# Softmax head by head, roots through the logarithm in one attention, and another order in a second one

## The chip, the core and the metric

The kernel runs on one core of one Trainium2 chip. It is one program for a whole network block pair: 512 tokens, 1024 features, float32 in and out. The metric is the device time of one execution in microseconds. The kernel before took 3534.41 us (median of 3 runs, 3533.99 to 3534.45).

The core has a matrix engine (TensorE, PE in the rows, its weight loads PEld), a vector engine (VectorE, DVE), an engine for pointwise functions (ScalarE, ACT), GpSimd (POOL) and a queue engine for transfers (SP). Each takes its instructions in a fixed order and stops at one that waits on a semaphore. ScalarE evaluates a function from a table set that must be active; where the next function is in another set, an ACT_TABLE_LOAD stands ahead of it.

## The reference, cut to what matters

One first block and then two layers of a second kind run in sequence. All attentions have 512 queries in four blocks of 128 rows.

```python
def rms_norm(x, g):
    y = xf * lax.rsqrt(jnp.mean(xf * xf, axis=-1, keepdims=True) + EPS)
    return y * g

# first block: three attentions over one input
oa = diff_attention(aq, ak, av, lam, bias_a)      # softmax(s0) - lam * softmax(s1), then @ v
ob = banded_attention(bq, bk, bv, bias_b, 128, sinks)
oc = nsa_attention(cq, kc, vc, ksel, ..., gates)  # three gated softmaxes
# each of the two layers after it
ya = chunked_relpos_attention(qa, ka, va, gq, gk, rel_bias)
yb = multiscale_pool(ub, w_pool, pool_scale)
yc = forgetting_attention(qc, kc, vc, gq, gk, f_lin + forget_bias)   # cumsum(log_sigmoid(f))
```

Queries and keys of every attention are normed by `rms_norm` over 64 features, so each pair of heads needs a reciprocal square root of a mean of squares for every token.

## The kernel before, in words

All matrix products of the weights are made of three float32r products (high and low halves, L1196 to L1198), 128 columns by 512 tokens. `plan` writes one list of steps, ORDER; every engine walks through that list and issues its own part of each step. So the order on each engine is written out by hand.

Attention works in duos: two heads for one block of 128 queries (`Duo`). A duo goes through these steps: `score` (two pairs of products on PE, L1269 or L1273, into PSUM banks 0 and 1; `minima` on DVE, L1669, adds the bias, negates and takes the row minimum of each half), `exp` (ScalarE, L1426, both halves, with row sums), `prob` (DVE makes the reciprocals of the sums, L1680 or L1690; ScalarE scales the rows, L1441; in the first attention L1435, L1437 and one DVE product L1684), `turn` (PE transposes the scaled rows, L1286), `copy` (ScalarE, L1456, from PSUM to pt_sb), `pv` (PE, L1311 or L1306). Semaphores row_min, exps and inverses count duos: each is raised once, after the second half.

`attend` puts these steps in a row of beats, for five kinds of attention: att_a, att_b and att_c in the first block, att_a2 and att_c2 in each layer. `scores(j)` issues duo j+2, `turns` and `copy` duo j+1, `products` duo j. `weave` lays dense products of other weights between the beats, by the weight of each beat. In att_b the beats are scores and products; turns and copy; exps; scale.

A normed group of queries or keys is a `Root`: ScalarE squares the product (L1399), PE sums over the 64 rows into bank 4 (L1255), ScalarE takes the square root (L1407), DVE the reciprocal in two halves (L1629), and DVE multiplies (`root_out`, L1645, r or k in the rows). The steps qsum, qinv and qfin of a root stand two, three and four pairs of chunks behind its dense group. att_a, att_b and each att_a2 have such groups among their dense work; in an att_a2 there are eight, beside the pool branch and the forget gate (`forget`: Abs, Exp, Ln on ScalarE, L1474 to L1478, then four operations on DVE, L1812 to L1818).

Dense groups of the mixed stages share few PSUM banks (att_a2 two, 6 and 7); a bank of a root's group is free only after `root_out`.

Of the kernel before, what the change touches and what calls it, by code (L numbers as in the profile page):

```python
# [31 lines left out]
PARTS = 2  # L32
# [31 lines left out]
HELD = {}  # L64
# [19 lines left out]
def take(bank):  # L84

    return HELD.get(bank)
# [124 lines left out]
class Root:  # L211
# [3 lines left out]
    dest: tuple  # L215
    src: object
    n: int = 0
    sum_before: tuple = None
    out: int = 0


def new_root(what, gain, dest, src):
    q = Root(what, gain, dest, src, tick("qk_squared"))
    for name in ("qk_summed", "qk_rooted", "qk_out"):
        assert tick(name) == q.n
    tick("qk_inverse", PARTS)
# [24 lines left out]
def normed(key, what, gain, dest, ring=BARE_RING):  # L251
    def after(g):
        q = new_root(what, gain, dest, g)
        READY[dest] = q.n
        HELD[g.bank] = ("qk_out", q.n)
    return dense("normed", key, after, ring=ring)
# [244 lines left out]
def attend(kind, layer):  # L501
# [6 lines left out]
    def scores(j):  # L508
        if j + 2 < n:
            u = duos[j + 2]  # L510
            u.n = tick("scores")
            for name in ("row_min", "exps", "inverses", "probs", "transposed", "pt_copied", "pv"):
                assert tick(name) == u.n
            u.s_before = [take(b) for b in SCORE_BANKS]
            HELD[SCORE_BANKS[0]] = HELD[SCORE_BANKS[1]] = ("probs" if kind == "att_a" else "row_min", u.n)
            u.need = max(READY[(Q_AT[kind], u.pair)], READY[keys_of(u)])
            if kind == "att_c":
                u.inv_before = take(SUM_BANK)
            put("score", u)
            if u.last:  # L520
                load_bias(u.bias.n + 2, u.n)
                masks.append([2, u.bias.n + 2])

    def turns(j):
# [304 lines left out]
def layer(l, m):  # L829
# [13 lines left out]
    q = [normed((l, "qc", i), "query", (l, 2), ("r2", i), ring) for i in range(4)]  # L843
    k = [normed((l, "kc", i), "key", (l, 3), ("r2", 4 + i), ring) for i in range(4)]
# [5 lines left out]
    for g in groups:  # L850
# [6 lines left out]
        if g in u:  # L857
            shifts, product = steps[u.index(g)]
            chain += shifts + [product]
    jobs += chain  # L860
    weave("att_a2", l, jobs)
    ring = MIX_RINGS["att_c2"]
    weave("att_c2", l, merge((l + 1, 1), "br_b", "set", ring) + merge((l + 1, 0), "br_a", "mid", ring))
# [122 lines left out]
def build(nc, x_in, weights, ada, first_small, layer_small, biases, lam_in, c_in, consts, out):  # L986
    ctx = ExitStack()
    with ctx:
# [383 lines left out]
        def _(act):  # L1372
# [30 lines left out]
            def root(q):  # L1403
                E.wait_ge("qk_summed", q.n)
                if q.n > 2:
                    E.wait_ge("qk_out", q.n - 2)
                fn(rs_t[:, q.n % 2, :], bank(SUM_BANK), ACT.Sqrt, **root_of(q.what)).then_inc(sem["qk_rooted"], 1)  # L1407

            def plain(g, dest):
                E.wait_at(g.done)  # L1410
# [7 lines left out]
            def exps(u):  # L1418

                w = u.width + sink_of(u)  # L1420
                E.wait_ge("row_min", u.n)
                for half in TWO:
                    s, r = s_sb[:, u.at + half, 0:w], u.at + half

                    to = bank(SCORE_BANKS[1], w) if u.kind == "att_a" and half else s
                    ins = fn(to, s, ACT.Exp, scale=-1.0, bias=row_min[:, r:r + 1], accum_out=row_sum[:, r:r + 1])  # L1426
                ins.then_inc(sem["exps"], 1)

            def prob(u):

                r, o = u.at, sink_of(u)
                E.wait_ge("inverses", u.n)
                factor = row_scale if u.kind == "att_c" else row_inv
                if u.kind == "att_a":
                    fn(row_scale[:, r + 1:r + 2], row_inv[:, r + 1:r + 2], ACT.Copy, scale=neg_lam[:])  # L1435
                    s = s_sb[:, r, 0:u.width]
                    fn(s, s, ACT.Copy, scale=factor[:, r:r + 1]).then_inc(sem["first_map"], 1)  # L1437
                    return
                for half in TWO:
                    s = s_sb[:, r + half, o:o + u.width]  # L1440
                    ins = fn(s, s, ACT.Copy, scale=factor[:, r + half:r + half + 1])  # L1441
                ins.then_inc(sem["probs"], 1)
# [39 lines left out]
            for step in ORDER:  # L1482
# [123 lines left out]
        def _(dve):  # L1606
# [17 lines left out]

            def inverse(q, part):
                w = S // PARTS
                r = rs_t[:, q.n % 2, part * w:(part + 1) * w]
                E.wait_ge("qk_rooted", q.n)
                v.reciprocal(r, r).then_inc(sem["qk_inverse"], 1)  # L1629

            def root_out(q):
                r = rs_t[:, q.n % 2, :]
                E.wait_ge("qk_inverse", PARTS * q.n)
# [14 lines left out]
            def minima(u):  # L1648
# [8 lines left out]
                if o:  # L1657
                    sinks = small[:, SM["sinks"] + 2 * u.pair:SM["sinks"] + 2 * u.pair + 2]
                    v.tensor_copy(s_sb[:, r:r + 2, 0:1], sinks.unsqueeze(2)).then_inc(sem["dve_chain"], 1)
                E.wait_ge("scores", u.n)  # L1660
                for half in TWO:
                    s = s_sb[:, r + half, o:]
# [3 lines left out]
                    else:  # L1666
# [5 lines left out]
                    if o and half == 0:  # L1672
                        E.settle()
                ins.then_inc(sem["row_min"], 1)

            def inverses(u):
                r = u.at
                E.wait_ge("exps", u.n)
                if u.kind != "att_c":
                    v.reciprocal(row_inv[:, r:r + 2], row_sum[:, r:r + 2]).then_inc(sem["inverses"], 1)  # L1680
                    if u.kind == "att_a":
                        E.wait_ge("first_map", u.n)
                        s, w = s_sb[:, r, 0:u.width], u.width
                        v.scalar_tensor_tensor(s, bank(SCORE_BANKS[1], w), row_scale[:, r + 1:r + 2], s, ALU.mult,  # L1684
                                               ALU.add).then_inc(sem["probs"], 1)
                    return

                E.wait_at(u.inv_before)
                inv = bank(SUM_BANK)[:, r:r + 2]
                v.reciprocal(inv, row_sum[:, r:r + 2]).then_inc(sem["dve_chain"], 1)  # L1690
                E.settle()
                c = 6 * u.pair + {"cmp": 0, "sel": 1, "win": 2}[u.br]
                gate = gates[:, u.i, c:c + 4:3]
                if u.br == "cmp" and u.i == 0:

                    v.scalar_tensor_tensor(row_scale[:, r:r + 2], inv, col(cst, CS["valid"]), gate, ALU.mult, ALU.mult)\
                        .then_inc(sem["inverses"], 1)
                    return
                v.tensor_tensor(row_scale[:, r:r + 2], inv, gate, ALU.mult).then_inc(sem["inverses"], 1)

            def cmp_gather(kv):
                E.wait_ge("plain_out", READY["k5", 3 + kv])
# [362 lines left out]
```

## Time and profile before

| | |
|---|---|
| median of 3 runs | 3534.41 us |
| the profiled execution | 3532.03 us, its span 3530.2 us |
| PE busy | 3413.2 us (97%) |
| PEld, DVE, ACT, POOL busy | 2741.6, 1196.1, 897.0, 2373.0 us |
| mean granted TensorE clock | 0.989 |
| ACT_TABLE_LOAD before L1407 / before L1426 | 30 / 36 |

The span has these mixed stages, read from the first to the last score product: att_a from 96.5 us, att_b from 232.4 us, att_c from about 330 us, an att_a2 from 1464.4 us and an att_c2 from about 1573 us, and the second layer's from 2720.6 and 2829 us. Everywhere else only dense products run on PE. PE's busy time counts a product also while it runs at the lower clock, so the granted clock of a stage is read beside it: 1.00 stands for 2.4 GHz and 0.50 for 1.2 GHz.

### The profile page before, as it was taken

The page shows a single profiled execution, that of the slowest core. Times are in us where ns is not written, and L with a number is a line of the kernel's source. Part 1 is how long each engine was busy: PE and PEld are TensorE (multiplying, and loading weights), DVE is VectorE, ACT ScalarE, POOL GpSimd, SP SyncE. Part 2 cuts the span into 40 slices and gives each one's busy share as a digit, 9 for nine tenths or more (in the row PEclk, how much of TensorE's full clock was granted, in tenths as well). Part 3 has the DMA queues.
Part 4 walks back from the last instruction along what each step waited for, and adds up shares of the span by engine and source line. Part 5 has one row for each costly group of instructions (what it writes and reads, how often), then busy time and mean ns, then how long its engine had stood idle before and what let it go on. Part 6 is the DMA issues. An engine that isn't in the chain of part 4 may idle for free.

```text
span 3530.2 us, 42234 instructions
## 1 busy us (share of the span) xinstructions
PE 3413.2 (97%) x17034; PEld 2741.6 (78%) x17034; DVE 1196.1 (34%) x2322; ACT 897.0 (25%) x1858; POOL 2373.0 (67%) x1242
## 2 busy tenths in 40 slices
PE   8878999999999999989999999999999899999999
PEld 6655777988898888657779888888887577788887
DVE  6554232433443234552223111332244531231111
ACT  2656552211120102354312000210012543221000
POOL 7514546787778776635677877687775546678775
PEclk9999999999999999999999999999999999999999
DMA  4212223354535442212233322254432222233232
GB/s 141 67 60 81 71 65 102 139 178 167 188 128 203 170 166 95 72 51 75 86 106 98 100 96 94 80 221 167 174 118 73 66 63 87 81 99 102 96 98 75
DMA packets 104771, 388.07 MB, mean 110 GB/s; under 512 B 12017, under 2 KB 12401, under 8 KB 98433
## 3 DMA queue, kind: packets, MB, share of 16 engines
q1 hardware_dynamic: 88272, 292.76, 25.5%
q10 hardware_dynamic: 16304, 92.62, 6.9%
q8 instruction: 135, 2.21, 0.3%
q14 instruction: 60, 0.48, 0.0%
HBM read 383.20 MB, written 2.13 MB: 109 GB/s over the span
## 4 chain that ended last, share of the span: by engine, by line
PE 89%; DVE 5%; ACT 4%; issue 1%; ACTq 0%; DVEq 0%
PE psum L1196 28%; PE psum L1198 27%; PE psum L1197 27%; PE psum L1269 2%; DVE rs_t L1629 2%; PE psum L1311 2%; PE psum L1286 2%; PE psum L1255 1%; DVE s_sb L1669 1%; ACT s_sb L1426 1%; ACT rs_t L1407 0%; ACT L1407 0%; ACT s_sb L1441 0%; ACT L1426 0%; DVE r L1645 0%
## 5 line engine op out<-in xcount | busy, mean ns | idle before, releaser
L1164 POOL TENSOR_TENSOR w_hi<-raw,ones 128x1024 fp32r<-128x1024 f32 (+2 forms) x593 | 1041.1, 1756 | 1000.0 <-PE psum L1198 992.1
L1167 POOL TENSOR_TENSOR w_lo<-raw,w_hi 128x1024 fp32r<-128x1024 f32 (+2 forms) x593 | 1317.8, 2222 | 46.6
L1196 PE MATMUL psum<-h_hi,w_hi 128*128 128x512 f32 (+2 forms) x2912 | 1141.5, 392 | 33.3 <-DVE r L1645 23.3
L1198 PE MATMUL psum<-h_hi,w_lo 128*128 128x512 f32 (+2 forms) x2912 | 1107.0, 380 | 0.0
L1197 PE MATMUL psum<-h_lo,w_hi 128*128 128x512 f32 (+2 forms) x2912 | 1106.5, 380 | 0.0
L1196 PEld LDWEIGHTS psum<-h_hi,w_hi 128*128 128x128 f32 (+1 forms) x2912 | 550.3, 189 | 170.6 <-issue 33.7
L1198 PEld LDWEIGHTS psum<-h_hi,w_lo 128*128 128x128 f32 (+1 forms) x2912 | 550.6, 189 | 106.2
L1197 PEld LDWEIGHTS psum<-h_lo,w_hi 128*128 128x128 f32 (+1 forms) x2912 | 551.2, 189 | 101.0 <-issue 6.7
L1196 PE MATMUL psum<-a_hi,w_hi 128*128 128x512 f32 (+1 forms) x1064 | 392.5, 369 | 0.0
L1197 PE MATMUL psum<-a_lo,w_hi 128*128 128x512 f32 (+1 forms) x1064 | 391.8, 368 | 0.0
L1198 PE MATMUL psum<-a_hi,w_lo 128*128 128x512 f32 (+1 forms) x1064 | 391.8, 368 | 0.0
L1894 DVE TENSOR_TENSOR psum<-g_sb,psum 128x512 f32<-128x512 f32 x120 | 83.5, 696 | 734.1 <-PE psum L1198 641.3
L1571 ACT ACTIVATE g_sb<-psum 128x512 f32<-128x512 f32 x120 | 71.7, 598 | 919.0 <-PE psum L1198 832.5
L1629 DVE RECIPROCAL rs_t<-rs_t 128x256 f32<-128x256 f32 x110 | 187.2, 1732 | 139.5 <-ACT rs_t L1407 139.4
L1197 PEld LDWEIGHTS psum<-a_lo,w_hi 128*128 128x128 f32 x1064 | 200.6, 189 | 33.6
L1196 PEld LDWEIGHTS psum<-a_hi,w_hi 128*128 128x128 f32 x1064 | 200.6, 189 | 33.5
L1198 PEld LDWEIGHTS psum<-a_hi,w_lo 128*128 128x128 f32 x1064 | 200.6, 188 | 33.2
L1903 DVE SCALAR_TENSOR_TENSOR x<-psum,res,x 128x512 f32<-128x512 f32 (+1 forms) x132 | 88.4, 670 | 357.4 <-PE psum L1198 357.4
L1578 ACT ACTIVATE a_hi<-psum 128x512 fp32r<-128x512 f32 x120 | 71.8, 598 | 494.4 <-DVE psum L1894 494.4
L1669 DVE CUSTOM_DVE_ANT_0 s_sb<-psum,bias_t 128x128 f32<-128x128 f32 (+3 forms) x224 | 100.5, 486 | 227.6 <-PE psum L1269 154.6
L1426 ACT ACTIVATE s_sb<-s_sb,row_min 128x128 f32<-128x128 f32 (+6 forms) x272 | 140.3, 517 | 146.9 <-DVE row_min L1669 143.6
L1759 DVE CUSTOM_DVE_ANT_0 ada_t<-ada_t,psum 128x1024 f32<-128x1024 f32 x144 | 167.7, 1214 | 0.0
(191 smaller groups left out, 3273.8 us busy)
## 6 DMA issues: line engine op xcount, KB each, us to landing
raw<-weights_dram SPq DMA_DIRECT2D x487, 512.0 KB, 3.4
ada_t<-ada_dram ACTq DMA_DIRECT2D x48, 1536.0 KB, 7.1
raw<-weights_dram SPq DMA_DIRECT2D x76, 256.0 KB, 2.7
raw<-weights_dram SPq DMA_DIRECT2D x32, 384.0 KB, 3.0
bias_t<-biases_dram ACTq DMA_DIRECT2D x36, 256.0 KB, 3.0
bias_t<-cum_dram ACTq DMA_DIRECT2D x16, 256.0 KB, 4.0
out_dram<-x SPq DMA_DIRECT2D x8, 256.0 KB, 2.0
raw<-weights_dram SPq DMA_DIRECT2D x4, 408.0 KB, 3.1
```

Of the source, the lines that this page charges most:

```text
L1164: nc.gpsimd.tensor_tensor(high, piece, ones[:, 0:1].to_broadcast([P, n]), ALU.mult)\
L1167: nc.gpsimd.tensor_tensor(w_lo[:, p % NR, 0:n], piece, high.bitcast(F32), ALU.subtract)\
L1196: mm(dst, lh, rh, start=first, stop=False)
L1197: mm(dst, lh, rl, start=False, stop=False)
L1198: return mm(dst, ll, rh, start=False, stop=last)
L1426: ins = fn(to, s, ACT.Exp, scale=-1.0, bias=row_min[:, r:r + 1], accum_out=row_sum[:, r:r + 1])
L1578: fn(a_hi[:, slot, :], bank(g.bank), ACT.Copy).then_inc(sem["act_hi"], 1)
L1629: v.reciprocal(r, r).then_inc(sem["qk_inverse"], 1)
L1669: ins = v.tensor_tensor_reduce(out=s[:, 0:w], in0=bank(SCORE_BANKS[half], w), in1=tile, scale=-1.0, scalar=sinks[:, half:half + 1] if o el ...
L1759: ins = v.tensor_tensor_reduce(out=part, in0=part, in1=c_bcast, scale=1.0, scalar=0.0, op0=ALU.mult, op1=ALU.add, accum_out=mod_raw[:, l, ...
L1894: v.tensor_tensor(bank(g.bank), g_sb[:, n % 2, :], bank(g.bank), ALU.mult)\
L1903: v.scalar_tensor_tensor(x[:, d, cs], bank(g.bank)[:, cs], res_of(which, d), x[:, d, cs], ALU.mult, ALU.add).then_inc(sem["x_added"], 1)
```

## The change

Three things change.

- Each half of a duo has its own count in row_min, exps and inverses. ScalarE takes the first half's exponential when the first minimum is there, DVE takes the first reciprocal when the first exponential is there, and ScalarE scales the first half when its reciprocal is there. In att_a the scaling of the first half comes ahead of the small product with lambda (row_scale). Each reciprocal (and in att_c each product with the gate) is now two instructions of one column. `load_bias` still waits for the second minimum.
- In each att_a2 the eight roots go through `exp(-0.5 * ln(mean))`, which is then refined once by `r * (1.5 - 0.5 * mean * r * r)`: on ScalarE Identity (mean in place, with epsilon), Ln, Exp and Square, on DVE two products. All of it lies in the steps qsum and qinv, where square root and reciprocals were. A step "tables" ahead of the stage loads a table set that holds both Ln and Exp.
- In att_b the beats become scores and products; exps; turns and copy; scale, as in att_c.

```diff
-def new_root(what, gain, dest, src):
+def new_root(what, gain, dest, src, logs=False):
...
+            for name in ("row_min", "exps", "inverses"):
+                assert tick(name, 2) == 2 * u.n
...
-        if kind == "att_b":
-            out += [(lambda j=j: (scores(j), products(j)), w), (lambda j=j: (turns(j), copy(j)), w),
-                    (lambda j=j: (exps(j), low(j)), w), (lambda j=j: scale(j), w)]
-        elif kind == "att_a":
+        if kind == "att_a":
...
-        elif kind in ("att_c", "att_c2"):
+        elif kind in ("att_b", "att_c", "att_c2"):
             out += [(lambda j=j: (scores(j), products(j)), w), (lambda j=j: (exps(j), low(j)), w),
                     (lambda j=j: (turns(j), copy(j)), w), (lambda j=j: scale(j), w)]
...
+                fn(mean, mean, ACT.Identity, **root_of(q.what)).then_inc(sem["act_chain"], 1)
+                E.settle()
+                fn(r, mean, ACT.Ln).then_inc(sem["act_chain"], 1)
+                E.settle()
+                fn(r, r, ACT.Exp, scale=-0.5).then_inc(sem["act_chain"], 1)
+                E.settle()
+                E.wait_ge("qk_out", q.n - 1)
+                fn(rs_t[:, (q.n + 1) % 2, :], r, ACT.Square).then_inc(sem["qk_squares"], 1)
...
-                E.wait_ge("row_min", u.n)
                 for half in TWO:
+                    E.wait_ge("row_min", 2 * u.n - 1 + half)
...
+                elif what == "tables":
+                    act.preload_act_table_set("natural_log_exp_and_others")
...
+                if q.logs and part == 0:
+                    E.wait_ge("qk_squares", q.squares)
+                    v.scalar_tensor_tensor(mean, mean, -0.5, rs_t[:, (q.n + 1) % 2, :], ALU.mult, ALU.mult)\
+                        .then_inc(sem["dve_chain"], 1)
+                    E.settle()
+                elif q.logs:
+                    v.scalar_tensor_tensor(r, mean, 1.5, r, ALU.add, ALU.mult).then_inc(sem["qk_rooted"], 1)
...
+                for half in TWO:
+                    E.wait_ge("exps", 2 * u.n - 1 + half)
+                    total, at = row_sum[:, r + half:r + half + 1], r + half
+                    if u.kind != "att_c":
+                        v.reciprocal(row_inv[:, at:at + 1], total).then_inc(sem["inverses"], 1)
+                        continue
```

ScalarE early in att_b, before (pt_sb is the copy, s_sb with row_inv the scaling, rs_t a root):

```order
L1441 ACTIVATE s_sb<-s_sb,row_inv 128x256 x2
L1456 ACTIVATE pt_sb<-psum 128x2x256
L1426 ACTIVATE s_sb,row_sum<-s_sb,row_min 128x257 x2
L1399 ACTIVATE sq_t<-psum 128x512
L1441 ACTIVATE s_sb<-s_sb,row_inv 128x256 x2
L1469 DMA bias_t<-biases_dram 128x512 x2
L1407 ACT_TABLE_LOAD
L1407 ACTIVATE rs_t<-psum,eps_t 128x512
L1456 ACTIVATE pt_sb<-psum 128x2x256
L1426 ACT_TABLE_LOAD
```

and now:

```order
L1463 ACTIVATE s_sb<-s_sb,row_inv 128x256 x2
L1445 ACTIVATE s_sb,row_sum<-s_sb,row_min 128x257 x2
L1478 ACTIVATE pt_sb<-psum 128x2x256
L1405 ACTIVATE sq_t<-psum 128x512
L1463 ACTIVATE s_sb<-s_sb,row_inv 128x256 x2
L1491 DMA bias_t<-biases_dram 128x512 x2
L1415 ACT_TABLE_LOAD
L1415 ACTIVATE rs_t<-psum,eps_t 128x512
L1445 ACT_TABLE_LOAD
L1445 ACTIVATE s_sb,row_sum<-s_sb,row_min 128x257 x2
L1478 ACTIVATE pt_sb<-psum 128x2x256
```

The exponentials of a duo moved ahead of the copy of the duo before it, behind a root too; the two table loads of a root in this stage are still there.

ScalarE in an att_a2 around its first root, before (f_t is the forget gate, r the pool branch's input):

```order
L1426 ACTIVATE s_sb,row_sum<-s_sb,row_min 128x256 x2
L1407 ACT_TABLE_LOAD
L1407 ACTIVATE rs_t<-psum,eps_t 128x512
L1456 ACTIVATE pt_sb<-psum 128x1024
L1441 ACTIVATE s_sb<-s_sb,row_inv 128x256 x2
L1469 DMA bias_t<-biases_dram 128x512 x2
L1416 ACTIVATE r_51<-psum 128x512
L1426 ACT_TABLE_LOAD
L1426 ACTIVATE s_sb,row_sum<-s_sb,row_min 128x384 x2
L1474 ACTIVATE f_t<-f_t 8x512
L1476 ACTIVATE f_t<-f_t 8x512
L1478 ACT_TABLE_LOAD
```

and now:

```order
L1445 ACTIVATE s_sb,row_sum<-s_sb,row_min 128x256 x2
L1419 ACTIVATE psum<-psum,eps_t 128x512
L1421 ACTIVATE rs_t<-psum 128x512
L1423 ACTIVATE rs_t<-rs_t 128x512
L1426 ACTIVATE rs_t<-rs_t 128x512
L1478 ACTIVATE pt_sb<-psum 128x1024
L1463 ACTIVATE s_sb<-s_sb,row_inv 128x256 x2
L1491 DMA bias_t<-biases_dram 128x512 x2
L1435 ACTIVATE r_51<-psum 128x512
L1445 ACTIVATE s_sb,row_sum<-s_sb,row_min 128x384 x2
L1496 ACTIVATE f_t<-f_t 8x512
L1498 ACTIVATE f_t<-f_t 8x512
```

Four dependent instructions stand where a load and a square root were, ahead of the same copy and scaling; the loads before the exponentials and before Ln are gone. The whole program has 84 table loads before and 54 now. On PE only four transposes of att_b move, each behind a piece of dense work that followed it.

## Rows read from the trace of the kernel before

**Rows 1.** Busy time by stage: stretch, length, PE, PEld, DVE, ACT, POOL, PEclk, DMA share, GB/s
```profile
96.50:232.40 135.90, 113.83 (x521) 82.98 (x520) 68.01 (x130) 83.20 (x170) 53.51 (x35) 0.94 0.21 66
232.40:302.00 69.60, 50.80 (x316) 31.87 (x316) 38.25 (x106) 43.96 (x105) 23.73 (x19) 0.88 0.28 94
...
330.00:547.00 217.00, 213.70 (x1298) 152.37 (x1298) 66.51 (x309) 120.84 (x344) 101.50 (x66) 0.99 0.20 63
1464.40:1573.00 108.60, 95.10 (x457) 62.89 (x456) 55.68 (x103) 59.70 (x112) 60.11 (x31) 0.94 0.21 72
```
**Rows 2.** Waits in att_a, 96.5 to 232.4: us in total, times, longest
```profile
PE psum L1269 <- DVE s_sb L1684: 16.0, 10, 5.7
```
**Rows 3.** Waits in att_b, 232.4 to 330
```profile
PE psum L1286 <- ACT s_sb L1441: 11.3, 9, 2.9
```
**Rows 4.** Waits in the first att_a2, 1464.4 to 1573
```profile
PE psum L1196 <- DVE r L1645: 7.0, 2, 6.2
PE psum L1286 <- ACT s_sb L1441: 4.5, 1, 4.5
```
**Rows 5.** Groups by line: out<-in, shapes, count, busy us, mean ns, idle before
```profile
L1629 DVE RECIPROCAL rs_t<-rs_t 128x256 f32<-128x256 f32 x110 | 187.2, 1732 | 139.5 <-ACT rs_t L1407 139.4
...
L1407 ACT ACT_TABLE_LOAD x30 | 38.5, 1283 | 4.3 <-DVE row_min L1669 3.6 <-issue 0.2
L1407 ACT ACTIVATE rs_t<-psum,eps_t 128x512 f32<-128x512 f32 x55 | 37.9, 688 | 66.4 <-PE psum L1255 66.2
L1743 DVE SCALAR_TENSOR_TENSOR psum<-sig_t,psum 128x512 f32<-128x512 f32 x48 | 33.4, 696 | 231.5 <-PE psum L1198 231.5
...
L1476 ACT ACTIVATE f_t<-f_t 8x512 f32<-8x512 f32 x2 | 1.3, 632 | 0.1
```
**Rows 6.** Timeline of one duo in att_a: start, us, engine, line, idle before and releaser
```profile
197.54 0.55 DVE L1669 CUSTOM_DVE_ANT_0 s_sb<-psum,bias_t 128x384 f32<-128x384 f32 x1
...
198.13 0.62 ACT L1426 ACTIVATE s_sb<-s_sb,row_min 128x384 f32<-128x384 f32 x1 [3.14 <-DVE row_min L1669]
...
201.90 0.49 ACT L1456 ACTIVATE pt_sb<-psum 128x384 f32<-128x384 f32 x1 [2.46 <-PE psum L1306]
```
**Rows 7.** Timeline of one duo behind a root in att_b
```profile
258.01 0.91 ACT L1441 ACTIVATE s_sb<-s_sb,row_inv 128x256 f32<-128x256 f32 x2 [0.23 <-DVE row_inv L1680]
258.97 0.66 PE L1286 MATMUL psum<-cst,s_sb 128*128 128x128 f32 x4 [1.83 <-ACT s_sb L1441]
...
259.66 0.60 ACT L1456 ACTIVATE pt_sb<-psum 128x512 f32<-128x512 f32 x1 [0.75 <-PE psum L1286]
```
**Rows 8.** Timeline of the forget gate in the first att_a2
```profile
1488.84 1.28 ACT L1426 ACT_TABLE_LOAD   x1
...
1492.71 1.28 ACT L1478 ACT_TABLE_LOAD   x1
...
1494.66 0.42 DVE L1812 TENSOR_SCALAR f_t<-f_t 8x512 f32<-8x512 f32 x1 [5.25 <-ACT f_t L1478]
...
1499.89 1.54 PE L1286 MATMUL psum<-cst,s_sb 128*128 128x128 f32 x6 [4.50 <-ACT s_sb L1441]
```
**Rows 9.** Busy time around that wait and behind a shorter one (columns as in the first group)
```profile
1495.40:1499.90 4.50, 0.01 (x1) 0.01 (x1) 4.20 (x10) 1.18 (x3) 4.35 (x2) 0.75 0.36 117
1499.90:1505.10 5.20, 5.20 (x16) 3.67 (x16) 3.13 (x5) 4.29 (x7) 2.47 (x3) 0.56 0.02 3
...
1532.20:1537.00 4.80, 4.80 (x21) 3.36 (x22) 1.19 (x5) 1.38 (x3) 2.14 (x1) 1.00 0.02 6
```
**Rows 10.** Timeline of the third root's scaling and of the turns that need it, first att_a2
```profile
1524.55 1.32 ACT L1441 ACTIVATE s_sb<-s_sb,row_inv 128x512 f32<-128x512 f32 x2
...
1527.16 1.04 PE L1286 MATMUL psum<-cst,s_sb 128*128 128x128 f32 x8
```
**Rows 11.** Timeline of the fifth root in the first att_a2
```profile
1558.62 1.02 PE L1255 MATMUL psum<-sq_t,cst 128*128 128x512 f32 x2
...
1559.52 1.28 ACT L1407 ACT_TABLE_LOAD   x1
```

More of the change, by code:

```diff
@@ L217 @@
     n: int = 0
+    logs: bool = False
     sum_before: tuple = None
+    inverses: int = 0
+    squares: int = 0
     out: int = 0
-def new_root(what, gain, dest, src):
-    q = Root(what, gain, dest, src, tick("qk_squared"))
+def new_root(what, gain, dest, src, logs=False):
+    q = Root(what, gain, dest, src, tick("qk_squared"), logs)
     for name in ("qk_summed", "qk_rooted", "qk_out"):
         assert tick(name) == q.n
-    tick("qk_inverse", PARTS)
+    if logs:
+        q.squares = tick("qk_squares")
+    else:
+        q.inverses = tick("qk_inverse", PARTS)
     put("qsq", q)
@@ L248, in new_root, with normed @@
     return q
-def normed(key, what, gain, dest, ring=BARE_RING):
+def normed(key, what, gain, dest, ring=BARE_RING, logs=False):
     def after(g):
-        q = new_root(what, gain, dest, g)
+        q = new_root(what, gain, dest, g, logs)
         READY[dest] = q.n
@@ L511, in scores @@
             u.n = tick("scores")
-            for name in ("row_min", "exps", "inverses", "probs", "transposed", "pt_copied", "pv"):
+            for name in ("probs", "transposed", "pt_copied", "pv"):
                 assert tick(name) == u.n
+            for name in ("row_min", "exps", "inverses"):
+                assert tick(name, 2) == 2 * u.n
             u.s_before = [take(b) for b in SCORE_BANKS]
-            HELD[SCORE_BANKS[0]] = HELD[SCORE_BANKS[1]] = ("probs" if kind == "att_a" else "row_min", u.n)
+            HELD[SCORE_BANKS[0]] = HELD[SCORE_BANKS[1]] = ("probs", u.n) if kind == "att_a" else ("row_min", 2 * u.n)
             u.need = max(READY[(Q_AT[kind], u.pair)], READY[keys_of(u)])
@@ L842, in layer @@
     f = plain((l, "f"), ("f",), ring, width=8)
-    q = [normed((l, "qc", i), "query", (l, 2), ("r2", i), ring) for i in range(4)]
-    k = [normed((l, "kc", i), "key", (l, 3), ("r2", 4 + i), ring) for i in range(4)]
+    q = [normed((l, "qc", i), "query", (l, 2), ("r2", i), ring, True) for i in range(4)]
+    k = [normed((l, "kc", i), "key", (l, 3), ("r2", 4 + i), ring, True) for i in range(4)]
     steps = [pool_steps(g, ring) for g in range(4)]
@@ L1406, in root @@
                     E.wait_ge("qk_out", q.n - 2)
-                fn(rs_t[:, q.n % 2, :], bank(SUM_BANK), ACT.Sqrt, **root_of(q.what)).then_inc(sem["qk_rooted"], 1)
+                r, mean = rs_t[:, q.n % 2, :], bank(SUM_BANK)
+                if not q.logs:
+                    fn(r, mean, ACT.Sqrt, **root_of(q.what)).then_inc(sem["qk_rooted"], 1)
+                    return
+                fn(mean, mean, ACT.Identity, **root_of(q.what)).then_inc(sem["act_chain"], 1)
[6 more added lines that the diff above has]
+                fn(rs_t[:, (q.n + 1) % 2, :], r, ACT.Square).then_inc(sem["qk_squares"], 1)
             def plain(g, dest):
@@ L1626, in inverse @@
                 w = S // PARTS
[L1627 to L1629 removed]
+                r, mean = rs_t[:, q.n % 2, :], bank(SUM_BANK)
+                if q.logs and part == 0:
[5 more added lines that the diff above has]
+                    v.scalar_tensor_tensor(r, mean, 1.5, r, ALU.add, ALU.mult).then_inc(sem["qk_rooted"], 1)
+                    E.wait_ge("qk_rooted", q.n)
+                else:
+                    r = rs_t[:, q.n % 2, part * w:(part + 1) * w]
+                    E.wait_ge("qk_rooted", q.n)
+                    v.reciprocal(r, r).then_inc(sem["qk_inverse"], 1)
             def root_out(q):
                 r = rs_t[:, q.n % 2, :]
[L1633 removed]
+                E.wait_ge("qk_inverse", q.inverses)
                 E.wait_ge("prep_loaded", 32)
@@ L1671, in minima @@
                                                  op1=ALU.min, accum_out=row_min[:, r + half:r + half + 1])
-                    if o and half == 0:
-                        E.settle()
-                ins.then_inc(sem["row_min"], 1)
+                    ins.then_inc(sem["row_min"], 1)
             def inverses(u):
                 r = u.at
[L1678 to L1698, printed above, removed]
@@ L1699, in inverses @@
-                v.tensor_tensor(row_scale[:, r:r + 2], inv, gate, ALU.mult).then_inc(sem["inverses"], 1)
+                if u.kind == "att_c":
+                    E.wait_at(u.inv_before)
+                for half in TWO:
[4 more added lines that the diff above has]
+                        continue
+                    inv = bank(SUM_BANK)[:, at:at + 1]
+                    v.reciprocal(inv, total).then_inc(sem["dve_chain"], 1)
+                    E.settle()
+                    c = 6 * u.pair + {"cmp": 0, "sel": 1, "win": 2}[u.br] + 3 * half
+                    gate, factor = gates[:, u.i, c:c + 1], row_scale[:, at:at + 1]
+                    if u.br == "cmp" and u.i == 0:
+                        v.scalar_tensor_tensor(factor, inv, col(cst, CS["valid"]), gate, ALU.mult, ALU.mult)\
+                            .then_inc(sem["inverses"], 1)
+                        continue
+                    v.tensor_tensor(factor, inv, gate, ALU.mult).then_inc(sem["inverses"], 1)
@@ L1701, in cmp_gather @@
+                if u.kind == "att_a":
+                    E.wait_ge("first_map", u.n)
+                    s, w = s_sb[:, r, 0:u.width], u.width
+                    v.scalar_tensor_tensor(s, bank(SCORE_BANKS[1], w), row_scale[:, r + 1:r + 2], s, ALU.mult,
+                                           ALU.add).then_inc(sem["probs"], 1)
             def cmp_gather(kv):
```

15 lines of the change are left out of this document (10 added, 5 removed).

## The prediction

> **What bounds the kernel now.** I read the busy time by stage first. The reader should compare each stage's length with PE's busy time and with PEclk. In the stretch of 217 us that is nearly all of att_c, PE works for 213.7 us at 0.99 of its clock [rows 1]: nothing on another engine can give much there. In att_a, att_b and the first att_a2 PE is idle for 22.1, 18.8 and 13.5 us and the clock is at 0.94, 0.88 and 0.94 [rows 1]. Only there can an attention that comes earlier move the end, since PE goes through one list and the stages follow each other.
>
> Second, the waits of PE by stage. In att_a the score products wait 16.0 us in 10 places for DVE's last product of the duo before [rows 2]. In att_b the turns wait 11.3 us in 9 places for ScalarE's scaling [rows 3]. In the first att_a2 there are two kinds: dense products wait 7.0 us for a root's output, 6.2 of it in one place, and one turn waits 4.5 us for the scaling [rows 4]. The second layer's att_a2 has the same steps, so each of its terms counts twice. Third, the timelines around these places, to see what really ends each wait.
>
> **The forget gate in att_a2.** The long wait of the turn ends a chain: exponentials, Abs, Exp and Ln on ScalarE, four operations of the gate on DVE, and behind them on DVE the reciprocal that the scaling needs. Two table loads of 1.28 us lie in it, at 1488.84 and 1492.71, and DVE begins at 1494.66 [rows 8]. Both loads go, as exponential and Ln share a set now: 2.57 us. Ahead of them stands the first root, which is longer on ScalarE now; I leave it 0.3 and take 2.3. That makes a wait of 4.5 us one of 2.2. Behind the 4.5 us the granted clock is 0.56 over 5.2 us; behind a wait of about two microseconds at 1532 it is 1.00 [rows 9]. So of the (1 - 0.56) x 5.2 = 2.3 us that the lower level costs I take back 2.0. Term: -4.3 per stage. If the clock falls all the same, it is -2.3.
>
> The Trainium skill, "ScalarE: Activation LUTs", section "What ACT_TABLE_LOAD costs", prices a switch at 1283 ns for the load and some 1380 ns of drain. The trace has the first and no room for the second here: from the load's start at 1492.71, 1.28 us of load and 0.63 of Ln (the Exp of that shape [rows 5]) end at 1494.62, and DVE starts 0.04 later [rows 8]. By the page's 2.66 us for each the whole wait would go and the term would be -6.5, in all 4 us less than my sum.
>
> **The eight roots of each att_a2.** Before, a root cost ScalarE one square root of 0.69 us and often a load of 1.28, and DVE two reciprocals of 1.73 [rows 5]: 4.15 us from PE's sum, 5.4 where the load is not hidden. Now ScalarE does four dependent instructions, 0.69 + 3 x 0.63 = 2.6 us, and DVE two products of 0.70 [rows 5]: 4.0 us. Of the new four the trace has no Identity into PSUM and no Ln of 128 rows; the square root and the Exp are the nearest rows. Each from 0.4 to 0.8 us would make the chain 3.0 to 4.6, so a root can come out 2.4 us earlier or 0.5 later; I take 4.0.
>
> Where the load was hidden the root's output thus stays where it was. Where it was not, it comes 1.1 to 1.4 us earlier. The 6.2 us wait is of that kind: the sum ends at 1559.64, the load runs from 1559.52 to 1560.80 [rows 11]. Term: -1.1. The rest of it stays: this place keeps about 5 us of waiting and its low clock.
>
> What is queued behind a root pays. On ScalarE that is the copy and the scaling: 2.6 - 0.69 = 1.9 us later. At the third root the scaling ended at 1525.87 and the turns began at 1527.16 [rows 10], a slack of 1.3 us, so PE waits some 0.6 there; I add 0.3 for the others. On DVE it is minima and reciprocals between the two parts: 2.6 + 0.7 instead of 0.69 + 1.73, so 0.9 later, with the second part shorter by 1.0. Term: +0.9. Together an att_a2 gives -4.3 - 1.1 + 0.9 = -4.5, both layers -9. From both ends: if every named wait and the low clock behind the gate went, 7.0 + 4.5 + 2.3 = 13.8 each; if all 16 scalings behind roots held PE by 1.9, +30.
>
> **Halves by themselves.** The first exponential no longer waits for the second minimum (0.48 us from start to start at 384 columns [rows 6]), and the first scaling no longer waits for a reciprocal behind the second exponential (0.23 us [rows 7]). The added instructions, a second reciprocal of one column per duo, lie under the second exponential of 0.5 us and more [rows 6].
>
> In att_a this ought to shorten the loop that the scores wait for, but look at the duo at 198: the exponentials waited for the minimum, and 3 us later the copy waited 2.46 us for PE's own product [rows 6]. What the exponential gains there is waited out at the copy, ahead of the scaling. Elsewhere in this stage the loads of the square roots, which stay, end the wait. I take 3 of the 10 waiting scores at 0.4: -1. The ends are -5 (10 x 0.48) and +1 (row_scale now behind the scaling).
>
> In att_c and att_c2 PE hardly waits; -1 for all three, within 1 either way. One more load per att_c2 (tanh is in another set) lies under dense products.
>
> **att_b.** Halves give 0.2 to 0.5 at each of nine waits: -3. The new order lets ScalarE run the next exponentials while PE turns, instead of behind the copy: before, scaling at 258.01, turn at 258.97, copy at 259.66 follow each other and the exponentials only then [rows 7]. That takes about 1.1 us out of the loop. But the copy, which PE's value products need, now stands behind exponentials and, at the four roots, behind both loads too. And at several waits DVE's reciprocals of 1.73, which stay, are what is late. I net the order at -1, with -7 (the waits of turns gone) and +8 (four roots, 2 us more at the value products) as its ends. Term: -4.
>
> **Sum.** -9 - 1 - 1 - 4 = -15 from the profiled execution's 3532.0 us: 3517. The three runs' median lies 2.4 above it, so 3519.
>
> **Rivals.**
> - Attention stops being late. The order in att_b removes most of the 11.3 us, and in att_a2 the loads gone from ScalarE spare more than the named waits, with the clock staying high after each: another -7 in att_b, -4 per att_a2, so -30 and 3504. For it: the clock at 0.88 in att_b [rows 1] says that waits there cost more than their length. Against: the reciprocals on DVE stay in att_a and att_b.
> - The wait changes its name. In att_b the value products wait for the copy as long as the turns did for the scaling; at the forget gate the wait shrinks but the clock falls all the same; the scalings behind roots give the rest back. Left are -2.3 + 1.5 per att_a2, and -2 elsewhere: about -4, 3531. For it: each engine's order is fixed, and turns and copies follow closely already [rows 7].
> - Slower: the roots' four instructions on ScalarE. From the point where a scaling behind a root ends less than 1.9 us before its turns, PE pays the difference; the slack of 1.3 at the third root [rows 10] is under that point. If all 16 scalings had no slack, +30 against -8.6 of the gate and -6 of the attentions elsewhere: +15, 3550. Against: four table loads of 1.28 us for every two roots are off the same engine, so it arrives at the roots earlier.
>
> **How the numbers follow.** Forecast 0.55, with 3510 to 3527 as its own range. First rival 0.17, second 0.18, slower 0.10. For a range of 8 in 10 I go from 3502, near the first rival, to 3533, which takes in the second; the slower one and a little on the low side are left out. This kernel's measurement tells 0.2%, about 7 us, from no change. Forecast and first rival lie beyond that: faster 0.72. The second rival lies within: 0.18. Slower 0.10.
>
> **What would show it.** In the profile after, the wait of the turn behind the forget gate should be near 2 us and the clock behind it 0.9 or more; the longest dense wait for a root's output about 5 us; from the sum to a root's output about 4.7 us with its last product; a new wait of turns of under 1 us behind some roots. att_b should be shorter by 2 to 6 us with more waits of value products for copies; att_a by about 1; att_c unchanged. I am wrong if ScalarE's four instructions take much over 2.6 us, if the clock falls behind the shorter wait, or if att_b grows.

## The result, and the profile after

| | before | after |
|---|---|---|
| median | 3534.26 us (4 runs, 3533.99 to 3534.45) | 3507.60 us (4 runs, 3504.77 to 3509.40) |
| ratio, with its 95% interval | | 0.9924 (0.9907 to 0.9941) |
| the profiled execution, its span | 3532.03, 3530.2 us | 3509.40, 3507.6 us |
| PE, DVE, ACT, POOL busy | 3413.2, 1196.1, 897.0, 2373.0 us | 3407.7, 1186.1, 883.3, 2370.5 us |
| mean granted clock | 0.989 | 0.992 |

The kernel is 26.7 us faster; 15 were forecast. Its 3507.6 lies within the range of 8 in 10 (3502 to 3533), but below the forecast's own (3510 to 3527), nearer to the first rival's 3504 than to the forecast's 3519. In a later session the same kernel took 3511.42 (3509.33 to 3515.16, five runs) beside 3533.56 of before, 22.1 less; both stand, and the last section says what is known of this spread.

The stages of the kernel after, cut at the score products of [rows 1] but for one end (stretch, length, PE, PEld, DVE, ACT, POOL, PEclk, DMA share, GB/s):

```profile
98.60:233.40 134.80, 113.99 (x519) 83.55 (x518) 69.89 (x146) 82.93 (x170) 53.49 (x35) 0.94 0.21 66
233.40:298.60 65.20, 48.86 (x319) 30.73 (x318) 39.42 (x118) 43.79 (x109) 19.81 (x17) 0.92 0.30 101
326.20:543.50 217.30, 214.78 (x1298) 153.27 (x1298) 79.81 (x403) 120.55 (x344) 101.51 (x66) 0.98 0.21 63
1459.00:1560.40 101.40, 93.52 (x457) 61.33 (x456) 45.71 (x114) 54.34 (x116) 58.79 (x31) 0.97 0.22 76
```

att_a is 1.1 us shorter, att_b's first part 5.1 (its stretch in [rows 1] ends 0.66 us ahead of the score product at 302.66, at which I cut here), att_c 0.3 longer, the first att_a2 7.2 shorter.

PE executes the same products in the same places, but for four transposes of att_b, so the lag of a score product against its counterpart before shows where the time went. I took the start of each group of score products from both timelines. The table gives by how much the lag changed in each part; the last line is the sum to the end of the second att_a2's stretch. "Third root" is the stretch between the two groups at 1525.2 and 1536.0 before, "the rest" goes from there to 1606.5, where the lag stands still.

| us | after | forecast |
|---|---|---|
| before the first score product | +2.1 | 0 |
| att_a | -1.1 | -1 |
| att_b and att_c, and the dense work up to the layers | -6.4 | -5 |
| an att_a2: forget gate | -5.0, -5.4 | -4.3 |
| an att_a2: third root | -1.3, -1.3 | +0.6 |
| an att_a2: the rest | -2.5, -2.0 | -0.8 |
| sum, with both att_a2 | -22.8 | -15 |

The +2.1 at the front is no effect of the change. In the kernel with att_b's order alone, where all steps up to att_b are those of before, it is +2.6, and in the one with the logarithms alone -0.1. The granted clock there is 1.00 before and with the logarithms alone, and 0.98 in the ten other traces.

### The profile page after: what moved, and what is told of

Same layout as the page of the kernel before. It is cut to its first block, busy times and chain, and to the rows that moved or that the text cites. A ratio compares the mean times of both kernels' runs of the same rounds, so it can differ in the third digit from the quotient of the medians.

```text
span 3507.6 us, 42466 instructions
## 1 busy us (share of the span) xinstructions
PE 3407.7 (97%) x17034; PEld 2738.9 (78%) x17034; DVE 1186.1 (34%) x2514; ACT 883.3 (25%) x1876; POOL 2370.5 (68%) x1242
## 4 chain that ended last, share of the span: by engine, by line
PE 91%; DVE 4%; ACT 4%; issue 1%; ACTq 0%; DVEq 0%
PE psum L1202 28%; PE psum L1204 27%; PE psum L1203 27%; PE psum L1275 2%; PE psum L1317 2%; PE psum L1292 2%; PE psum L1261 1%; DVE rs_t L1663 1%; DVE s_sb L1704 1%; ACT s_sb L1445 0%; ACT s_sb L1463 0%; ACT L1445 0%; ACT L1415 0%; PE psum L1253 0%; ACT rs_t L1415 0%
## 5 line engine op out<-in xcount | busy, mean ns | idle before, releaser
L1663 DVE RECIPROCAL rs_t<-rs_t 128x256 f32<-128x256 f32 x78 | 132.3, 1729 | 68.2 <-ACT rs_t L1415 68.2
## 6 DMA issues: line engine op xcount, KB each, us to landing
ada_t<-ada_dram ACTq DMA_DIRECT2D x48, 1536.0 KB, 7.1
```

## The chain at the forget gate, after

Around the gate [rows 8] now reads: Ln without a load behind the Exp, then DVE's chain, then the turn.

```profile
1486.47 0.63 ACT L1500 ACTIVATE f_t<-f_t 8x512 f32<-8x512 f32 x1
...
1487.13 0.41 DVE L1848 TENSOR_SCALAR f_t<-f_t 8x512 f32<-8x512 f32 x1 [3.08 <-ACT f_t L1500]
...
1489.01 1.21 DVE L1854 TENSOR_TENSOR_SCAN f_t<-f_t 8x512 f32<-8x512 f32 x1
...
1491.49 0.33 PE L1292 MATMUL psum<-cst,s_sb 128*128 128x128 f32 x1 [1.45 <-ACT s_sb L1463]
```

The wait is 1.45 instead of 4.50 (0.95 instead of 4.49 in the second layer), and the clock in it and behind it stays at its upper level, where [rows 9] had 0.75 and 0.56:

```profile
1488.00:1491.50 3.50, 2.05 (x11) 1.06 (x7) 3.20 (x11) 1.19 (x3) 1.38 (x1) 1.00 0.13 21
1491.50:1496.50 5.00, 5.00 (x28) 3.49 (x28) 4.88 (x6) 3.41 (x8) 4.14 (x4) 1.00 0.25 95
```

Not only the loads are gone. Before, the scan began 1.07 us behind a split of weights on GpSimd and took 2.08; after, it begins 1.11 ahead of the split (at 1490.12) and takes 1.21:

```profile
1495.47 2.08 POOL L1164 TENSOR_TENSOR w_hi<-raw,ones 128x1024 fp32r<-128x1024 f32 x1 [3.82 <-PE psum L1198]
...
1496.54 2.08 DVE L1818 TENSOR_TENSOR_SCAN f_t<-f_t 8x512 f32<-8x512 f32 x1
```

The new root by groups of instructions (count, busy us, mean ns, idle before): four on ScalarE of 0.66, 0.60, 0.63 and 0.63 us, two on DVE of 0.70 and 0.68.

```profile
L1654 DVE SCALAR_TENSOR_TENSOR psum<-psum,rs_t 128x512 f32<-128x512 f32 x16 | 11.2, 700 | 88.6 <-ACT rs_t L1426 88.6
L1658 DVE SCALAR_TENSOR_TENSOR rs_t<-psum,rs_t 128x512 f32<-128x512 f32 x16 | 10.9, 684 | 0.2
L1419 ACT ACTIVATE psum<-psum,eps_t 128x512 f32<-128x512 f32 x16 | 10.6, 662 | 19.8 <-PE psum L1261 19.7
L1426 ACT ACTIVATE rs_t<-rs_t 128x512 f32<-128x512 f32 x16 | 10.1, 632 | 0.5
L1423 ACT ACTIVATE rs_t<-rs_t 128x512 f32<-128x512 f32 x16 | 10.1, 631 | 0.5
L1421 ACT ACTIVATE rs_t<-psum 128x512 f32<-128x512 f32 x16 | 9.6, 598 | 0.5
```

The waits of PE in the first att_a2 (1450 to 1590; total, times, longest), against [rows 4]; a wait of 2.0 us of the pool branch's product for pool_d, which the forecast read for the clock behind it [rows 9] and gave no term, is gone:

```profile
PE psum L1202 <- DVE r L1679: 5.5, 2, 5.0
PE psum L1292 <- ACT s_sb L1463: 2.3, 3, 1.4
```

## The experiments

"Before" took 3534.07, 3533.46 and 3533.56 us in the three sessions of these runs, single runs 3530.1 to 3539.1. Ratios are to before.

**The three parts alone.** Heads by themselves, without logarithms and with att_b's former order; in the kernel after:

```diff
...
-        elif kind in ("att_b", "att_c", "att_c2"):
+        elif kind in ("att_c", "att_c2"):
...
-    q = [normed((l, "qc", i), "query", (l, 2), ("r2", i), ring, True) for i in range(4)]
...
+    q = [normed((l, "qc", i), "query", (l, 2), ("r2", i), ring) for i in range(4)]
...
-    put("tables")
```

Expected: 

> Only the heads by themselves: two increments per duo for minima, exponentials and reciprocals; roots by square roots and reciprocals as before, att_b in its order of before. My theory: the halves give about 1 us in att_a, 3 in att_b and 1 in the stages with att_c, nothing in the layers' att_a2: 5 us less than before, 3529. Rival (what the trace after suggests): they are also a part of the gain in att_a2, by 1 us or more per layer, since the first head's scaling is ready earlier: 8 to 10 less, 3525. Second rival: another wait of the loop ends last everywhere: within 1 us of before, 3534.

Measured: 3535.04, ratio 0.9999 (0.9990 to 1.0009). So the second rival came true and not my 5 us. att_a became 1.2 us shorter, as forecast; att_b and att_c together 0.7; nothing was gained in att_a2.

The new order in att_b alone, in the kernel before:

```diff
-        if kind == "att_b":
-            out += [(lambda j=j: (scores(j), products(j)), w), (lambda j=j: (turns(j), copy(j)), w),
-                    (lambda j=j: (exps(j), low(j)), w), (lambda j=j: scale(j), w)]
...
-        elif kind in ("att_c", "att_c2"):
+        elif kind in ("att_b", "att_c", "att_c2"):
```

Expected: 

> Only the order of att_b's beats (exponentials ahead of the turns and the copy) in the kernel before. My theory: waits of turns for the scaling go, waits of value products for the copy come, net -1 us: 3533. Rival: the order is the whole of att_b's gain: -4, 3530, with att_b alone shorter. Other side: without the halves the copy stands behind both exponentials and both loads, and att_b grows by up to 8: 3542.

Measured: 3531.16, ratio 0.9992 (0.9983 to 1.0001): the interval holds no gain too, but the trace puts 4.5 us into att_b and att_c.

The logarithms alone, in the kernel before (new_root, root, inverse and "tables" as in the change, the rest as before):

```diff
...
+    q = [normed((l, "qc", i), "query", (l, 2), ("r2", i), ring, True) for i in range(4)]
+    k = [normed((l, "kc", i), "key", (l, 3), ("r2", 4 + i), ring, True) for i in range(4)]
...
+    put("tables")
```

Expected: 

> Only the roots by logarithms in the layers' att_a2 and the set of tables loaded ahead of it, in the kernel before. Theory from the trace after: nearly all of what att_a2 and the start of att_c2 gave there (8.7 us per layer) is the loads that go, so 17 less: 3517, with the turn behind the forget gate waiting about 1.5 us. Rival (the sum of the forecast): 4.5 per layer, so 9 less: 3525; the rest of the 17 then belongs to the halves.

Measured: 3516.53, ratio 0.9952 (0.9940 to 0.9964). The two att_a2 gave 7.6 and 7.3 us. So the logarithms carry two thirds of the gain (17.5 of 26.7 us).

**Two loads back at the gate,** in the kernel after:

```diff
+                act.preload_act_table_set("sqrt_and_others")
+                act.preload_act_table_set("natural_log_exp_and_others")
                 fn(f_t[:, 1, :], f_t[:, 1, :], ACT.Ln, bias=1.0).then_inc(sem["forget_act"], 2)
```

Expected: 

> The kernel after with two table loads put back ahead of the forget gate's Ln in each layer (square root's set, then logarithm's set again), nothing else. Theory of the gate: 2.57 us back on the chain to the turn, whose wait goes from 1.45 to about 4 us, and the clock behind it falls again: 2.6 + 1 to 2 us per layer, 7 to 9 us more than the kernel after's 3507.6, so 3515 to 3517. Rival without the clock: the wait alone, 5.1 more, 3512.7. Rival that the gain at this place is not the loads: no more than 1 us above 3507.6.

Measured: 3519.82, ratio 0.9959 (0.9947 to 0.9971), 8 to 12 above the kernel after and above the range expected. The timeline:

```profile
1485.43 1.28 ACT L1500 ACT_TABLE_LOAD   x1
...
1486.72 1.28 ACT L1501 ACT_TABLE_LOAD   x1
...
1490.56 2.08 DVE L1856 TENSOR_TENSOR_SCAN f_t<-f_t 8x512 f32<-8x512 f32 x1
...
1493.90 0.48 PE L1292 MATMUL psum<-cst,s_sb 128*128 128x128 f32 x1 [4.46 <-ACT s_sb L1463]
```

and the clock around the wait and behind it:

```profile
1490.00:1493.50 3.50, 0.00 (x0) 0.00 (x0) 3.40 (x7) 0.77 (x2) 3.42 (x2) 0.77 0.43 152
1493.50:1498.50 5.00, 4.60 (x13) 3.66 (x14) 3.50 (x9) 2.03 (x6) 2.88 (x3) 0.50 0.02 3
```

The wait is 4.46 again and the clock is at its lower level. At the gate this kernel is 5.3 us behind the kernel after, 6.1 in the second layer: the whole gain of the place is undone by 2.57 us of loads. Of the 5.3, 3.0 is the wait and 2.3 the clock (0.50 over 4.60 us of products). The wait grew by more than the loads since the scan begins behind GpSimd's split again (1.04 us) and takes 2.08 instead of 1.21.

**The pool branch at the third root.** Before, the product for the pool branch waits at 1532.16, as DVE's difference pool_d takes 2.29 us. GpSimd began a split of weights 0.15 ahead of it:

```profile
1529.67 1.89 POOL L1164 TENSOR_TENSOR w_hi<-raw,ones 128x1024 fp32r<-128x1024 f32 x1 [4.56 <-PE psum L1198]
1529.82 2.29 DVE L1801 TENSOR_TENSOR pool_d<-pool_s,r 128x512 f32<-128x512 f32 x1
...
1532.16 0.70 PE L1369 MATMUL psum<-pool_d,lay 128*128 128x512 f32 x1 [1.99 <-DVE pool_d L1801]
```

After, pool_d comes no earlier: the root's output begins 5.59 us and pool_d 6.91 behind the root's sum on PE, where they were at 5.60 and 6.92. But the turns wait 0.53 for their late scaling, the wait that the forecast had priced at 0.6, and begin 0.70 later against the sum. The split waits for a product of PE behind them and begins 0.75 later, so that pool_d now runs ahead of it. Before, the sum began at 1522.90 and the turns at 1527.16 [rows 10]. After:

```profile
1512.58 1.02 PE L1261 MATMUL psum<-sq_t,cst 128*128 128x512 f32 x2
...
1517.54 1.09 PE L1292 MATMUL psum<-cst,s_sb 128*128 128x128 f32 x8 [0.53 <-ACT s_sb L1463]
...
1518.17 0.75 DVE L1679 SCALAR_TENSOR_TENSOR r<-psum,lay,rs_t 128x512 f32<-128x512 f32 x1
...
1519.49 0.69 DVE L1837 TENSOR_TENSOR pool_d<-pool_s,r 128x512 f32<-128x512 f32 x1
...
1520.11 1.89 POOL L1170 TENSOR_TENSOR w_hi<-raw,ones 128x1024 fp32r<-128x1024 f32 x1 [5.33 <-PE psum L1204]
1520.54 0.70 PE L1375 MATMUL psum<-pool_d,lay 128*128 128x512 f32 x1
```

These distances are the same to 0.01 us in both layers of every kernel with the logarithms, pool_d of the test below apart, and those of before in every one without. To test the hold, pool_d comes 0.9 us later in the kernel after:

```diff
+                for _ in range(2 if g == 1 else 0):
+                    v.tensor_scalar(src[:, 16:S], src[:, 16:S], 1.0, None, ALU.mult).then_inc(sem["dve_chain"], 1)
+                    E.settle()
```

Expected: 

> The kernel after with the second pool difference of each layer (pool_d, 128x512 on DVE) 0.9 us later, by two products with 1.0 of 0.45 us each ahead of it. Theory that DVE is held while GpSimd runs a split: at 1519.49 in the trace after, pool_d came 0.6 us ahead of the split at 1520.11 and took 0.69; 0.9 later it falls into the split, takes about 2.3, and the pool's product on PE waits 1.9 to 2 us in each layer, 3511 to 3514 with a clock that may fall behind. Rival without the hold: pool_d takes 0.69, the product waits 0.55, 3508.7 at most.

Measured: 3515.28, ratio 0.9942 (0.9928 to 0.9956), 4 to 8 above the kernel after; the range expected ended at 3514.

```profile
1520.36 2.01 POOL L1170 TENSOR_TENSOR w_hi<-raw,ones 128x1024 fp32r<-128x1024 f32 x1 [5.33 <-PE psum L1204]
1520.65 2.27 DVE L1840 TENSOR_TENSOR pool_d<-pool_s,r 128x512 f32<-128x512 f32 x1
...
1522.97 1.05 PE L1375 MATMUL psum<-pool_d,lay 128*128 128x512 f32 x1 [2.11 <-DVE pool_d L1840]
```

So 0.9 us more on DVE cost PE 2.11 of waiting, as pool_d ends 0.55 behind GpSimd's instruction, before as here. The place gave back 3.8 us in this layer (clock 0.66 behind the wait) and 2.2 in the other (clock 1.00). The Trainium skill, "SBUF — State Buffer", section "Summary: rules for kernel authors", states it: where a DVE instruction has two inputs in SBUF while one of GpSimd reads SBUF, the second to issue is blocked until the first has finished. The trace agrees: pool_d takes 2.29 and 2.27 begun behind the split, 0.69 ahead of it. The scan of the gate, also with both inputs in SBUF, shows the same in both layers of all twelve traces: 2.08 begun 0.9 to 1.1 us behind the split, 1.21 begun 0.9 or more ahead of it.

**The split inside att_b.** The kernel after with att_b's former order:

```diff
...
+        if kind == "att_b":
+            out += [(lambda j=j: (scores(j), products(j)), w), (lambda j=j: (turns(j), copy(j)), w),
+                    (lambda j=j: (exps(j), low(j)), w), (lambda j=j: scale(j), w)]
...
-        elif kind in ("att_b", "att_c", "att_c2"):
+        elif kind in ("att_c", "att_c2"):
```

Expected: 

> The kernel after with att_b's beats in the order of before; heads by themselves and roots by logarithms stay. Theory from the three parts run alone: the order is what att_b gives (4 to 5 us between 261 and 299 us, not by fewer us of waiting but by the clock behind the waits), so this takes about 4 more than the kernel after: 3512, turns waiting some 11 us for the scaling again. Rival (the forecast: 3 of att_b's 4 by the halves): 3508.6.

Measured: 3515.40, ratio 0.9942 (0.9930 to 0.9955). And the kernel after without the heads by themselves (exponentials shown; minima, reciprocals and scaling likewise):

```diff
+                E.wait_ge("row_min", u.n)
                 for half in TWO:
-                    E.wait_ge("row_min", 2 * u.n - 1 + half)
...
-                    ins.then_inc(sem["exps"], 1)
+                ins.then_inc(sem["exps"], 1)
```

Expected: 

> The kernel after without the halves by themselves (row_min, exps and inverses raised once per duo); roots by logarithms and att_b's new order stay. The forecast's split: 1 in att_a, 3 in att_b, 1 in the att_c stages are lost, 3512.6. Rival from halves_alone, which was no faster than before: 1.2 in att_a, nothing in att_b, about 1 in each att_a2 where the scaling is now late behind a root: 3511, with att_b unchanged. Second rival: halves are worth nothing, 3507.6.

Measured: 3514.05, ratio 0.9941 (0.9928 to 0.9953). Change of lag in att_b and att_c together, one line for each code that these stages have, two to four executions each:

| att_b and att_c, us | former order | new order |
|---|---|---|
| heads together | 0 (before), -3.0 (logarithms alone) | -4.5 (order alone), -6.9 (logarithms and order) |
| heads by themselves | -0.7 (halves alone), -0.6 (former order) | -4.6, -6.9 (after, twice), -6.9 (loads back), -4.6 (pool_d late) |

Executions in one cell differ by up to 3.0. On the mean the new order gives 4.6 us (-5.7 against -1.1); the halves give nothing that stands out of that spread. The former-order kernel lost the 4 as expected. The halves' worth beside the logarithms lies in att_a, some -0.9; the rest of att_a2 owes them nothing, as shown further on.

What the order does is fewer waits, and a higher clock beside it. Between att_b's first score product and att_c's (232.36 to 325.35 before, 233.42 to 321.58 after) the waits of PE in the kernel after are

```profile
PE psum L1317 <- ACT pt_sb L1478: 8.9, 6, 1.9
PE psum L1275 <- DVE row_min L1704: 6.7, 2, 5.9
PE psum L1362 <- ACT cmp_g L1566: 3.0, 1, 3.0
PE psum L1292 <- ACT s_sb L1463: 1.1, 1, 1.1
PE psum L1261 <- ACT sq_t L1405: 0.3, 1, 0.3
```

20.0 us, and before

```profile
PE psum L1286 <- ACT s_sb L1441: 11.3, 9, 2.9
PE psum L1269 <- DVE row_min L1669: 5.7, 1, 5.7
PE psum L1356 <- ACT cmp_g L1542: 4.1, 1, 4.1
PE psum L1311 <- ACT pt_sb L1456: 1.2, 2, 0.9
PE psum L1255 <- ACT sq_t L1399: 0.3, 1, 0.3
```

22.6. Most of the waits have changed their name, from turns to value products. All of PE's idle time between these two products is 22.3 to 22.6 us in the four traces with the former order, and 18.6 to 20.9 in the six with the new one and att_b's square roots. Of the 4.8 us by which the stage is shorter, 2.1 are idle time and 2.7 the same products at a higher clock; with the order alone 4.0 and 1.4. The clock rose in the second part of the stage. Between the score products at 265.94 and 302.66 before:

```profile
265.94:302.66 36.72, 28.49 (x199) 17.61 (x199) 14.96 (x46) 25.11 (x64) 22.52 (x16) 0.86 0.41 137
```

After:

```profile
266.64:298.65 32.01, 24.22 (x200) 14.97 (x199) 15.68 (x54) 24.99 (x66) 17.98 (x13) 1.00 0.46 157
```

It is 1.00 there in all four traces of the kernels with after's att_b, 0.95 without the halves, 0.90 with the order alone, and 0.86 to 0.90 with the former order.

**The roots of att_a and att_b too.** With logarithms for b, ks and cq and for att_a's own norm, and the set loaded again behind tanh, gelu and the one square root left:

```diff
-                new_root("differential", ("small", "subln", 0), ("r0", u.pair), u)
+                new_root("differential", ("small", "subln", 0), ("r0", u.pair), u, True)
...
-    b = [normed(("bq", i), "query", ("small", "gain", 2), ("r1", i), ring) for i in range(4)]
+    b = [normed(("bq", i), "query", ("small", "gain", 2), ("r1", i), ring, True) for i in range(4)]
...
+                    act.preload_act_table_set("natural_log_exp_and_others")
```

Expected: 

> The kernel after with the roots of att_a and att_b by logarithms as well (the three kinds of normed groups and att_a's own norm), and the set loaded again behind the gates' tanh, the gelu and the square root of the compressed keys. Theory: the two reciprocals of 1.73 us and the loads of each root are what ends the waits of att_a (15 us of waiting scores) and of att_b, so about 10 of the waiting and the clock behind it go: 3492 to 3498. Rival: ScalarE's 2.6 us instead of 0.7 and two loads of 1.28 frees only 0.7 us per root, and each engine's order holds the loop as before: 3503 or so. Other side: the copy and scaling behind each root come 1.9 us later where the load was hidden: 3510.

Measured: 3501.47, ratio 0.9907 (0.9893 to 0.9920). att_a, where the waits of scores were [rows 2] and are 15.0 in the kernel after, became 11.3 us shorter than before (8.2 in its second trace):

```profile
PE psum L1276 <- DVE s_sb L1738: 9.9, 8, 2.6
```

att_b and att_c gave 6.6, as in other kernels with the new order. In time less was gained than the theory had: 3501.47 is nearer to the rival's 3503. But the rival had each engine's order hold the loop as before, and att_a's 8 to 11 us speak against that. Both kernels again, side by side, unchanged.

Expected of the kernel after: 

> The kernel after, unchanged, beside the next one on the same chip. The theory that runs of one program differ only by the clock behind the same waits, and by the first 50 us: the waits by stage are those of the first profile within 0.3 us (att_b 24 to 25 us in all, the turn behind the forget gate 1.4), the clock behind them may differ, and the time lies between 3504 and 3512. Rival: the waits themselves differ by more than 1 us.

Expected of the other: 

> The kernel with all roots of the attentions of the first block by logarithms too, beside the kernel after on the same chip. From its trace att_a ends 10 us and att_c 10 to 12 us earlier than in the kernel after, of which the medians showed 6: it should be 6 to 10 us below the kernel after here, 3499 to 3502. Rival: the gain was the clock's luck in one session, within 3 us of the kernel after.

Measured: 3511.42 (0.9941, 0.9928 to 0.9953) and 3502.15 (0.9911, 0.9897 to 0.9924): the version with all these roots is 9 us faster than the kernel after. The waits of the kernel after, by stage, were those of its first profile within 0.2 us, as the theory had it; its time went above the range given, which ended at 3512, in two of five runs.

## Why the prediction was right, and where its sizes were not

The direction and the mechanism at the gate were right. The size of an att_a2 was not the forecast's: -8.7 us in each layer, where the forecast had -4.5 and the first rival -8.5, for loads that spare more than the named waits.

- **Forget gate.** Right in mechanism, shown by the loads put back: -4.3 forecast, -5.0 and -5.4 measured. The wait shrank to 1.45 and 0.95, not 2.2: behind the loads the scan on DVE also went from 2.08 to 1.21, as it now begins ahead of GpSimd's split, which I had not counted. Of the drain that the Trainium skill, "ScalarE: Activation LUTs", section "What ACT_TABLE_LOAD costs", adds to a load, and which would have made the term -6.5, nothing is seen: with the loads put back the next instruction starts 0.01 behind each 1.28.
- **Fifth root.** Forecast -1.1, about 5 us left; the wait went from 6.18 to 5.02, and over the five us behind it the clock is 0.60 still (0.65 before).
- **Cost of the four instructions.** 2.6 us forecast, 2.52 busy. From the sum's end at 1548.03 to the waiting dense product 5.02; I had 4.7 with the last product. Two turns behind roots now wait 0.53 and 0.34 for their scaling, the +0.9 of that term.
- **Third root: a term put at nothing.** I wrote that a root without a load in its way "stays where it was" and priced the place by its turns alone, +0.6. Both held: the root's output begins 5.59 us behind its sum, 5.60 before, and the turns come 0.70 later. What I left out is the wait of 1.99 for pool_d one place further on. It goes since PE's later turns make the split later, and the split no longer begins ahead of pool_d: 0.70 - 1.99 is the -1.3. That a delay gave a gain was luck, and no part of the forecast. With the clock that falls behind that wait in some executions the same place is worth up to 3.
- **att_a.** Forecast -1: -0.9 to -1.2 in the six traces with the halves and the square roots of this stage, 0 to -0.3 in the three without the halves.
- **att_b.** The term -4 came out, its split did not: halves -3 and order -1 was the wrong way round; the halves give nothing that the traces can tell from chance. That the value products would wait for copies was right (8.9 us in 6 places), and the second rival's "the wait changes its name" holds for most of the waiting: turns and value products together waited 12.5 us before and 10.0 after. The rest of the gain is the clock in the second part, a clock "staying high" as the first rival had it.
- **att_c.** Forecast -1: from its first score product to its last the lag changes by +0.2 here and by -0.9 in the second trace of the same kernel. The -1.8 in the dense work behind it is +0.1 in that second trace.

The sum missed 7.8 us of the traces' 22.8: 1.9 at each third root, 0.7 and 1.1 at the gates, 1.7 and 1.2 in the rest of the two att_a2, 1.5 in the first block, less 2.1 at the front. The rest of att_a2 gave -2.5 and -2.0 against -0.8. PE idles 7.8 and 7.3 us there before and 5.9 to 6.0 in each layer of every kernel with the logarithms, with the halves or without, so 1.9 and 1.5 belong to the logarithms and none to the halves. What is left is the clock: the same products take 53.6 to 55.3 us there from one trace to the next.

## What to carry to other kernels

A function that needs another table set costs its load where a chain with a waiting TensorE runs through it, and there once more in the clock behind the wait: price both, and look for a formula that stays in the set in use. When an instruction on DVE, or one of GpSimd that waits for PE, moves by a microsecond, look whether the two now meet: here 0.7 us on PE made 2.0 of waiting go. Judge a gain of a few us by the lag of the same products in several executions, stage by stage and between the same products on both sides: single runs of one kernel lie up to 9 us apart, and a window of fixed time lets waits of another stage in.

## What the runs showed of the hardware

The clock decides differently behind the same wait. In the kernel with the halves alone the product waits 1.99 us for pool_d in both layers of one execution (1532.42 and 2790.31), and the five microseconds behind it are

```profile
1532.50:1537.50 5.00, 5.00 (x13) 3.42 (x14) 0.88 (x3) 1.38 (x3) 2.07 (x1) 0.66 0.01 2
2790.30:2795.30 5.00, 4.99 (x21) 3.52 (x22) 1.38 (x8) 1.55 (x4) 2.19 (x1) 1.00 0.02 9
```

So the 1.00 of [rows 9], on which I built the rule for a wait of two microseconds, was one of two outcomes. Behind the gate's wait the clock fell in every trace where it was 4.3 to 4.5 us, and in none where it was 0.9 to 1.6. Waits repeat within 0.3 us from one execution to the next, the clock behind them does not; that is what is left to explain that before takes 3530 to 3539 us, though no run here holds the clock fixed to show it.
